# A decoder layer on eight cores: last output blocks by token halves, sums off GpSimd, four staging tiles

**Profile.** How to read it: one execution, slowest core, us unless ns; L and a number is a source line. 1 busy time by engine, 2 the same in 40 slices (tenths; PEclk the granted TensorE clock), 3 DMA queues, 4 the chain that set the end, 5 groups by cost and what they waited for, 6 DMA issues and landing times.

```text
span 2423.8 us, 53754 instructions; the slowest of 8 cores (2412.3 to 2423.8 us)
## 1 busy us (share of the span) xinstructions
PE 2252.1 (93%) x19732; PEld 1078.4 (44%) x19732; DVE 1055.5 (44%) x1671; ACT 1575.1 (65%) x1395; POOL 532.4 (22%) x895
## 2 busy tenths in 40 slices
PE   8898898999999798999999999999999999999895
PEld 3443444444444343444544444444444444444342
DVE  4746455455544433433244244324424422444533
ACT  2255867777777775776777777677777777762211
POOL 0432322312212211320230131013013101402301
PEclk9999999999999899999999999999999999999997
DMA  7975765866768757357345645635563563554542
GB/s 180 194 183 134 198 155 154 200 159 168 191 138 178 172 153 184 110 153 212 113 143 175 175 122 160 188 114 151 165 179 110 170 187 110 150 176 135 158 145 91
DMA packets 230141, 383.77 MB, mean 158 GB/s; under 512 B 35072, under 2 KB 156160, under 8 KB 227840
## 3 DMA queue, kind: packets, MB, share of 16 engines
q1 hardware_dynamic: 194032, 295.87, 42.0%
q0 software_dynamic: 35424, 84.34, 16.8%
q10 hardware_dynamic: 432, 0.11, 0.0%
HBM read 350.19 MB, written 72.02 MB: 174 GB/s over the span
## 4 chain that ended last, share of the span: by engine, by line
PE 71%; ACT 11%; DVE 6%; issue 6%; DMA 3%; POOL 2%; SPq 1%; DVEq 0%; ACTq 0%; POOLq 0%
PE pbig L473 71%; ACT s_pt L1325 5%; DVE s_tmp L1090 1%; ACT s_sq L592 1%; DMA s_winKV<-w_in 1%; ACT L489 1%; DVE s_vst L767 1%; DMA s_at<-attn_s 1%; ACT s_pt L1330 1%; POOL s_pt L1334 1%; DMA conv_s<-s_cvst 1%; SPq L438 1%; DVE s_x L1092 1%; DMA s_qr<-q_s 1%; ACT s_rstd L489 1%
## 5 line engine op out<-in xcount | busy, mean ns | idle before, releaser
L1325 ACT ACTIVATE s_pt<-pbig,s_bias 128x2048 bf16<-128x2048 f32 x512 | 1006.3, 1965 | 424.2 <-PE pbig L473 409.8
L473 PE MATMUL pbig<-s_h,s_wr 128*128 128x512 bf16 x2816 | 671.1, 382 | 17.8 <-DVE s_sa L1157 17.6
L473 PEld LDWEIGHTS pbig<-s_h,s_wr 128*128 128x128 bf16 x2816 | 253.5, 98 | 379.1 <-issue 123.7
L473 PEld LDWEIGHTS pbig<-s_vr,s_pt 128*128 128x128 bf16 x8832 | 345.4, 98 | 160.0 <-issue 38.5
L473 PE MATMUL pbig<-s_vr,s_pt 128*128 128x65 bf16 x8832 | 366.5, 194 | 17.1 <-DVE s_atok L1365 8.2
L473 PE MATMUL pbig<-s_qr,s_kr 64*128 64x512 bf16 x1024 | 309.5, 382 | 48.7 <-ACT s_pt L1325 32.0
L1157 DVE SCALAR_TENSOR_TENSOR s_sa<-s_th,pbig 128x512 f32<-128x512 f32 x176 | 120.9, 687 | 492.2 <-ACT s_th L1156 429.8
L473 PE MATMUL pbig<-s_qw,s_kr 64*128 64x512 bf16 x1024 | 310.8, 384 | 0.0
L1334 POOL TENSOR_SCALAR_AFFINE_SELECT s_pt<-s_pt 128x128 bf16<-128x128 bf16 x256 | 90.0, 352 | 837.8 <-ACT s_pt L1330 790.4
L473 PE MATMUL pbig<-s_actA,s_wr 128*128 128x512 bf16 x1024 | 254.6, 382 | 1.6 <-DVE s_sa L1157 1.1
L514 POOL TENSOR_TENSOR s_ssA<-s_ssA,s_sqr 128x512 f32<-128x512 f32 x98 | 131.8, 1345 | 462.2 <-ACT s_sqr L507 458.6
(11 more groups left out here) (170 smaller groups left out, 2311.4 us busy)
## 6 DMA issues: line engine op xcount, KB each, us to landing
s_wr<-wg_b SPq DMA_DIRECT2D x88, 512.0 KB, 4.0
s_wr<-wu_b SPq DMA_DIRECT2D x88, 512.0 KB, 4.5
s_wr<-wd_b SPq DMA_DIRECT2D x128, 352.0 KB, 3.2
s_vr<-v_s SPq DMA_DIRECT2D x288, 130.0 KB, 3.5
s_kr<-k_s SPq DMA_DIRECT2D x448, 64.0 KB, 3.8
s_xs<-xT POOLq DMA_DIRECT2D x48, 512.0 KB, 7.6
s_u<-u_s POOLq DMA_DIRECT2D x32, 540.0 KB, 11.9
s_x<-xT POOLq DMA_DIRECT2D x32, 512.0 KB, 6.0
```

The lines of the kernel that those rows point to most:

```text
L473: P.op("pe", lambda e: e.matmul(out, lhsT=lhsT, rhs=rhs, start=start, stop=stop, **kw), reads=reads, writes=[wkey])
L1325: P.op("act", lambda e: e.activation(out=p[:], in_=pbig[:, 0:4, :], func=AF.Exp, bias=bias[:, c, h:h + 1], scale=1.0), reads=bk + bias.key ...
```

**Old kernel.**

| | before |
|---|---|
| measured | 2428.17 us median of 2 (2427.61 to 2428.73) |
| the profiled execution | 2425.35 us, span 2423.8 us on its slowest core |
| spans of the 8 cores | 2412.3 to 2423.8 us |
| TensorE busy | 2252.1 us, 93% |
| ScalarE, VectorE, GpSimd busy | 65%, 44%, 22% |
| mean TensorE clock granted | 0.977 to 0.983 of full speed |
| 921 to 932 us | TensorE busy 3.40 of 11 us, clock 0.66 |
| 2240 to 2300 us | TensorE busy 50.40 of 60 us, clock 0.92 |
| 2400 to 2424 us | TensorE busy 0.92 us, VectorE 11.92 us |

**Task.**

```python
for l in range(DEPTH):                                # DEPTH = 1; x is 4 x 8192 x 1024
    h = rmsnorm(x, g_mix_pre[l])
    proj = h @ w_in[l]
    a_val, a_gate, q, k, v, f_logit = jnp.split(proj, splits, axis=-1)
    u = a_val * jax.nn.sigmoid(a_gate)
    u = causal_depthwise_conv(u, conv_w[l], conv_b[l])          # width 31, 512 channels
    conv_out = jax.nn.silu(layernorm(u, conv_ln_g[l], conv_ln_b[l]))
    log_f = jax.nn.log_sigmoid(f_logit + b_forget[l])
    attn = forgetting_attention(heads(q), heads(k), heads(v), log_f.transpose(0, 2, 1))
    mix = jnp.concatenate([conv_out, attn_out], axis=-1) @ w_out[l]
    x = x + rmsnorm(mix, g_mix_post[l])
    h = rmsnorm(x, g_ffn_pre[l])
    y = (jax.nn.silu(h @ w_gate[l]) * (h @ w_up[l])) @ w_down[l]  # 1024 -> 2816 -> 1024
    x = x + rmsnorm(y, g_ffn_post[l])
```

**Modification.** Six edits. The last chunk's convolution output is staged in four tiles (two of them the idle `ust` pair), where it was two, and the flush of earlier stores falls away. The first chunk's residual is formed by VectorE alone, where GpSimd took two of eight blocks. For the last chunk, the residual operations come every tick and the squares go as eight bf16 tiles into eight matmuls, where they were summed on GpSimd. The sums of squares of the FFN output of the last two chunks run on VectorE. The closing norm of the chunk before is placed after the second FFN group in the last chunk (before: the first), and in all chunks its operations are spaced every 3 ticks and its stores every 6. Output blocks 5, 6 and 7 of the last chunk are computed for tokens 0 to 255 and then for 256 to 511; the norm, the residual and the stores of the first half are placed within the second half's blocks, and a one-element Ln is put in at output block 1.

```diff
@@ -816,7 +816,7 @@
 
         def steps(cb):
             A, AK = acc[:, cb, :], [acc.keys[cb]]
-            L, C = m2, cvst[cb % 2]
+            L, C = m2, (cvst if cb < 2 or j < NOWN - 1 else ust)[cb % 2]
 
             def one():
                 P.op("dve", lambda e: e.tensor_tensor(out=A, in0=A, in1=mean[:], op=ALU.subtract), reads=AK + mean.keys, writes=AK)
@@ -829,7 +829,7 @@
                      reads=AK + vecs.keys, writes=AK)
 
             def three():
-                if cb >= 2:
+                if cb >= 2 and j < NOWN - 1:
                     flush("cvst")
                 P.op("dve", lambda e: e.scalar_tensor_tensor(out=C[:], in0=L[:], scalar=1.0, in1=A, op0=ALU.add, op1=ALU.mult),
                      reads=AK + L.keys, writes=C.keys)
@@ -1124,18 +1124,22 @@
         b = bank()
         yield from stats(*((sq, 8, b) if j == 0 else (hlA, 2, b)))
         norm_tail(b, rstd, 1.0 / D)
+        def square(k):
+            return (lambda: P.op("act", lambda e: e.activation(out=sq[:, k, :], in_=X[:, k, :], func=AF.Square), reads=[X.keys[k]], writes=[sq.keys[k]])), [X.keys[k]], "act"
+
         if j == 0:
             def first(ob):
-                eng, T = ("pool", ssV) if ob > 5 else ("dve", tmp[ob % 2])
+                T = tmp[ob % 2]
 
                 def f():
-                    P.op(eng, lambda e: e.tensor_tensor(out=T[:], in0=mix[:, ob, :], in1=rstd[:], op=ALU.mult), reads=[mix.keys[ob]] + rstd.keys, writes=T.keys)
-                    P.op(eng, lambda e: e.tensor_tensor(out=X[:, ob, :], in0=T[:], in1=X[:, ob, :], op=ALU.add), reads=T.keys + [X.keys[ob]], writes=[X.keys[ob]])
+                    P.op("dve", lambda e: e.tensor_tensor(out=T[:], in0=mix[:, ob, :], in1=rstd[:], op=ALU.mult), reads=[mix.keys[ob]] + rstd.keys, writes=T.keys)
+                    P.op("dve", lambda e: e.tensor_tensor(out=X[:, ob, :], in0=T[:], in1=X[:, ob, :], op=ALU.add), reads=T.keys + [X.keys[ob]], writes=[X.keys[ob]])
                 return f
-
-            def square(k):
-                return (lambda: P.op("act", lambda e: e.activation(out=sq[:, k, :], in_=X[:, k, :], func=AF.Square), reads=[X.keys[k]], writes=[sq.keys[k]])), [X.keys[k]], "act"
-            defer("x1", [first(ob) for ob in (0, 6, 1, 2, 7, 3, 4, 5)], 1)
+            defer("x1", [first(ob) for ob in range(8)], 1)
+            defer("x1", [square(k) for k in range(8)], 4)
+            return
+        if j == NOWN - 1:
+            defer("x1", [resid(mix, V_GPOST, X, ob) for ob in range(8)], 2)
             defer("x1", [square(k) for k in range(8)], 4)
             return
         defer("x1", [resid(mix, V_GPOST, X, ob) for ob in range(8)], 2, 2)
@@ -1144,7 +1148,7 @@
     def A3(j):
         flush("x1")
         b = bank()
-        yield from stats(*((sq, 8, b) if j == 0 else (hlA, 2, b)))
+        yield from stats(*((sq, 8, b) if j in (0, NOWN - 1) else (hlA, 2, b)))
         norm_tail(b, rstd, 1.0 / D)
         defer("h2", [scale_by(x1[j % 2], V_GFPRE, rstd, h2, k) for k in range(8)], 2)
 
@@ -1168,6 +1172,54 @@
             yield from up_block(Wg, Wu, fg * 2 + f2, f2)
         w_use[0] += 2
         w_pump()
+
+    def final():
+        J, X, hw = NOWN - 1, x1[(NOWN - 1) % 2], CH // 2
+        W = [wr[(w_use[0] + n) % NWR] for n in range(6)]
+        R = (rstd, ssA)
+        fbk = iter((5, 6, 7, 0, 1, 2, 3, 5))
+
+        def block(p, n, mid=None):
+            b, ob, c = next(fbk), 5 + n, slice(p * hw, p * hw + hw)
+            for h in range(2):
+                for f in range(11):
+                    ff = h * 11 + f
+                    mm(pb[b][:, 0:hw], W[2 * n + h][:, f * 128:(f + 1) * 128], actT(ff)[:, c], ff == 0, ff == NFB - 1, W[2 * n + h].keys + [actK(ff)], PB(b))
+                    if ff % 4 == 3:
+                        yield 2 * MM
+                if mid and h == 0:
+                    mid()
+            P.op("act", lambda e: e.activation(out=sq[:, 3 * p + n, 0:hw], in_=pb[b][:, 0:hw], func=AF.Square), reads=[PB(b)], writes=[sq.keys[3 * p + n]])
+            P.op("dve", lambda e: e.tensor_scalar(out=mix[:, ob, c], in0=pb[b][:, 0:hw], scalar1=V(V_GFPOST + ob), scalar2=None, op0=ALU.mult),
+                 reads=[PB(b)] + vecs.keys, writes=[mix.keys[ob]])
+            yield 3 * MM
+
+        def total(p):
+            b, c, r = next(fbk), slice(p * hw, p * hw + hw), R[p]
+            rows_ = [(hlA[:, 0, c], hlA.keys[0]), (hlA[:, 1, c], hlA.keys[1]), *((sq[:, 3 * p + m, 0:hw], sq.keys[3 * p + m]) for m in range(3))]
+            for n, (t, key) in enumerate(rows_):
+                mm(pb[b][:, 0:hw], ones_bf[:], t, n == 0, n == 4, ones_bf.keys + [key], PB(b))
+            norm_tail(b, r, 1.0 / D, hw)
+
+        def close(p):
+            c, r = slice(p * hw, p * hw + hw), R[p]
+            for ob in range(8):
+                T, o, ok = tmp[ob % 2], (mix if p else X)[:, ob, c], (mix if p else X).keys[ob]
+                P.op("dve", lambda e, ob=ob, T=T: e.tensor_tensor(out=T[:, 0:hw], in0=mix[:, ob, c], in1=r[:, 0:hw], op=ALU.mult),
+                     reads=[mix.keys[ob]] + r.keys, writes=T.keys)
+                P.op("dve", lambda e, ob=ob, T=T, o=o: e.tensor_tensor(out=o, in0=T[:, 0:hw], in1=X[:, ob, c], op=ALU.add),
+                     reads=T.keys + [X.keys[ob]], writes=[ok])
+                if ob % 2:
+                    Y = mix if p else X
+                    st("sp", yT_d[J, :, ob - 1:ob + 1, c], Y[:, ob - 1:ob + 1, c], Y.keys[ob - 1:ob + 1], [("y", J, p, ob)], (X.name, "o", 4 * p + ob // 2))
+
+        for n in range(3):
+            yield from block(0, n)
+        yield from block(1, 0, lambda: (total(0), close(0)))
+        yield from block(1, 1)
+        yield from block(1, 2)
+        total(1)
+        close(1)
 
     def down_ob(j, ob):
         W = [wr[(w_use[0] + h) % NWR] for h in range(2)]
@@ -1184,11 +1236,11 @@
         if j == NOWN - 1:
             P.op("dve", lambda e: e.tensor_scalar(out=mix[:, ob, :], in0=pb[b][:], scalar1=V(V_GFPOST + ob), scalar2=None, op0=ALU.mult),
                  reads=[PB(b)] + vecs.keys, writes=[mix.keys[ob]])
-            eng = "dve" if ob > 4 else "pool"
-            defer("sqy", list(sq_pair(mix, ob, ob == 0, ssV, b, eng)) + [lambda: split(ssV, hlA, eng)] * (ob == 7))
+            defer("sqy", list(sq_pair(mix, ob, ob == 0, ssV, b, "dve")) + [lambda: split(ssV, hlA, "dve")] * (ob == 4))
             return
+        eng = "dve" if j == NOWN - 2 else "pool"
         P.op("dve", lambda e: e.tensor_copy(out=mix[:, ob, :], in_=pb[b][:]), reads=[PB(b)], writes=[mix.keys[ob]])
-        defer("sqy", gated(sq_pair(mix, ob, ob == 0, ssV), mix, ob) + [lambda: split(ssV, hlA)] * (ob == 7))
+        defer("sqy", gated(sq_pair(mix, ob, ob == 0, ssV, None, eng), mix, ob) + [lambda: split(ssV, hlA, eng)] * (ob == 7))
 
     def N2(j):
         X = x1[j % 2]
@@ -1199,19 +1251,9 @@
 
         def out(g):
             return lambda: st("sp", yT_d[j, :, 2 * g:2 * g + 2, :], X[:, 2 * g:2 * g + 2, :], X.keys[2 * g:2 * g + 2], [("y", j, g)], (X.name, g))
-        if j == NOWN - 1:
-            for n, ob in enumerate((0, 6, 1, 2, 7, 3, 4, 5)):
-                eng, T = ("pool", sqr[n // 4]) if ob > 5 else ("dve", tmp[ob % 2])
-                P.op(eng, lambda e, ob=ob, T=T: e.tensor_tensor(out=T[:], in0=mix[:, ob, :], in1=rstd[:], op=ALU.mult),
-                     reads=[mix.keys[ob]] + rstd.keys, writes=T.keys)
-                P.op(eng, lambda e, ob=ob, T=T: e.tensor_tensor(out=X[:, ob, :], in0=T[:], in1=X[:, ob, :], op=ALU.add),
-                     reads=T.keys + [X.keys[ob]], writes=[X.keys[ob]])
-            for ob in (0, 1, 2, 6, 3, 4, 7, 5):
-                st("sp", yT_d[j, :, ob:ob + 1, :], X[:, ob:ob + 1, :], X.keys[ob:ob + 1], [("y", j, ob)], (X.name, "o", ob))
-            return
         r = [resid(mix, V_GFPOST, X, ob) for ob in range(8)]
-        defer("n2", r, 2)
-        defer("n2", [out(g) for g in range(4)], 7, 2)
+        defer("n2", r, 2, 3)
+        defer("n2", [out(g) for g in range(4)], 7, 6)
 
     def f_stream():
         yield ("need", 0)
@@ -1233,7 +1275,7 @@
             flush("h2")
             for fg in range(NFG):
                 yield from up_group(fg)
-                if fg == 0 and j > 0:
+                if fg == (0 if nxt else 1) and j > 0:
                     yield from N2(j - 1)
                 if j == 0:
                     if fg == 0:
@@ -1259,8 +1301,13 @@
                     yield from A2(j + 1)
                 if nxt and ob == 5:
                     yield from A3(j + 1)
+                if not nxt and ob == 5:
+                    flush("sqy")
+                    yield from final()
+                    break
+                if not nxt and ob == 1:
+                    P.op("act", lambda e: e.activation(out=rec[0][:, 0:1], in_=epsb[:], func=AF.Ln), reads=epsb.keys, writes=rec[0].keys)
                 yield from down_ob(j, ob)
-        yield from N2(NOWN - 1)
 
 
```

**Effect.** New time over old: 0.9854, so faster.

The changed kernel took 2394.92 us median of 11 runs (lowest 2390.08), the kernel before 2427.95 us of 10 beside it. The ratio is 0.9854, with a 95% interval of 0.9843 to 0.9866: about 35 us off, or 2392 us from the 2427 us of before. The medians include some runs in which the cores of one die ran at a lower clock; the ratios, and the times given for the experiments, leave those out.

The account below looks back on a forecast made before the run. TensorE, busy 93% of the span, was taken to bound the kernel. Terms of minus 6, 4.5, 6, 1.5 and 8.5 us summed to about minus 26.5, so 2402 us, range 2394 to 2412.

Parts of the forecast that it names:

- the tail: Behind the last matmul: last three output blocks by halves, table load gone from the chain, last VectorE operation near 25.5; minus 8.5 us.
- the forecast's way to the slower side: Half-width matmuls expose weight loads, 98 ns on 66 more, 6.5 us; a reordered attention stage loses too, ending at 2435 us.
- the closing norm in the last chunk: Last FFN chunk: previous chunk's norm later and paced; 3.08 us stall, slowed matmuls and a 1.48 us stall go; minus 6.
- the norm before the last FFN: Before the last FFN chunk: bf16 squares into eight matmuls remove TensorE's 4.28 us wait for a GpSimd sum; minus 4.5 us.
- four staging tiles, minus 6: Last convolution norm: VectorE's 8.21 us stand and TensorE's 7.21 go; loads behind may give 1 to 2 us back.
- small waits elsewhere: Away from the other terms' places: paced norms and the VectorE-only first residual take small waits; minus 1.5 us.

**Why the prediction was right or wrong.**

**The main cause, outright.** The forecast was a gain of 26.5 us; the measured gain was about 35, a ratio of 0.9854. TensorE, busy 93% of the span, lost time to stops that operations on slower engines made, and to the slower matmuls behind them; the change removed them at the last chunk and thinned them in the middle. The edits of the last chunk alone, in the kernel before, shortened the stages from the end of chunk 6's up projections on by 20.7 us, and the mean span of the 8 cores by 19.9 of the 34.7 us that the whole change gave. Pacing the closing norms alone gave 7.7 us of mean span, VectorE alone for the first residual 4.6, four staging tiles alone 3.1. These four add up to 35.3. That is one profile of each; by the times of all their runs the four give about 20, 10, 8 and 5 us, 43 in sum, with intervals of 2 to 4 us to either side on the last three (the first has two runs and no interval). How far the parts overlap stays open.

**Right: the tail.** The prediction computed the last three output blocks by halves of the tokens, and gave 25.5 us from the first of them to the last VectorE operation, and a gain of 8.5. It took 25.4 us, and the stage lost 8.6. The matmuls on 256 tokens hid their weight loads: a block of 22 began 2.40 us after the one before it, against 4.75 for a whole one. So the forecast's way to the slower side, exposed weight loads of 98 ns, did not come about. The first half's close held VectorE until 17.4 us (17.5 forecast), and closing pairs took 0.86 us, as estimated. With the one-element Ln that loads the table early left out, the tail was 1.5 us longer. On the switch the Trainium skill, page "ScalarE: Activation LUTs", section "What ACT_TABLE_LOAD costs", states about 1283 ns for the load; the trace shows 1.28 us, with the early Ln left out and in the kernel before.

**Right: the closing norm in the last chunk.** Moving it later and pacing it was to give 6 us; the stage of the last FFN lost 6.1, the same with the last chunk's edits alone. TensorE's waits in it fell from 4.7 to 0.5 us and its busy time from 74.1 to 72.3, as the prediction had it: the stops go, and the slow matmuls behind them. Whether the place or the pacing did it was not tested.

**Right in mechanism, small in size: the norm before the last FFN.** Eight bf16 squares in place of a GpSimd sum were to give 4.5 us, for a stop of 4.28; the stage lost 6.4. On the slowest cores of the two profiles, TensorE stood or worked on sums for 5.85 us before (2253.27 to 2259.12) and for 1.73 us after (2237.48 to 2239.21), and the next 16 matmuls took 5.32 us before and 3.62 after: gains of 4.1 and 1.7, of the 6.0 that lie between these two cores. The term left out the second stop, 0.6 us, between the two matmuls on the sums, and their slow clock. With chunk 6's sums of squares put back on GpSimd the stage stayed at 44.9 us, so the squares in bf16 did it.

**Wrong: four staging tiles, minus 6.** The step said that VectorE's stand for a store, and TensorE's 7.21 us stop behind it, go, and that the loads behind give back 1 to 2 us. The stand went. But in the changed kernel TensorE waited 1.8 to 6.1 us on the 8 cores, 3.7 on the mean, for the load of chunk 1's convolution output. The program issues this load behind the last store, and it came 0.4 us after it on every core; then it took 5.6 to 9.9 us to land, where it had taken 4.1 to 6.3 when it came later. Issued just before the stores were two weight loads of 512 KB, and on the slowest core a store issued at 908.40 landed only after 13.7 us, just behind them. The stop was also smaller than its price on most cores: 4.4 to 7.2 us, 5.9 on the mean, and 7.21 was the slowest core's. The tiles alone shortened their stage by 1.9 us and the mean span by 3.1. With the first use of the load moved behind one more FFN group the wait went away, but the stage got only 0.7 us shorter, as the wait for the exponentials grew from 3.1 to 7.0 us.

**Wrong: paced norms and the first residual, "small waits elsewhere", minus 1.5.** This failed step is why the time lies below the range: alone the two gave 7.7 and 4.6 us of mean span, with ratios of 0.9958 and 0.9967. The term had no row behind it. The cost did not stand in TensorE's waits for the FFN's own VectorE operation, which were 5.1 us between the FFNs of chunks 1 and 5 with and without the pacing. It stood under other names: in that stage the pacing took 2.3 us off the waits for the exponentials, 1.5 off those for `s_atok`, the small VectorE operation that frees the attention's accumulator, and 2.5 off TensorE's busy time for the same matmuls. At one such place a residual pair ahead of `s_atok` made a stop of 2.42 us (0.95 with the pacing), with eight matmuls behind it at 2.61 us (1.90). At another VectorE's backlog stretched GpSimd's masks from 1.82 to 2.78 us. And in the first residual GpSimd's two blocks stretched VectorE's operations from 0.69 to 1.57 us, which held the squares, and through ScalarE's order the exponentials: TensorE waited 2.95 us in place of 0.97, and the next eight matmuls took 3.60 us in place of 1.90. What of the pacing's gain is due to a changed order of TensorE's work stays open; and the gain of the first residual in its own stage varied between 0.1 and 4.7 us over the profiles of the four kernels that share it, as waits for loads of keys and for a store came in its place.

By profile the errors are minus 3 on the tiles, plus 2 on the norm and plus 11 on the last two, plus 10 in sum; the mean span missed the forecast by 8.

**What to carry to other kernels.**

When a slow engine's queue holds both bulk work with time to spare and small operations that free a buffer for the busiest engine, spread the bulk work out; look for its cost in every wait whose releaser sits in that queue, not only in waits on the bulk work itself. Before adding buffers to remove a wait for a store, look at what the program issues behind that store in the same queue: here a load came next, and TensorE then waited for the load, which came due behind other transfers. A tail of matmul, norm and store gets shorter by splitting it in tokens as long as the halved matmuls still hide their weight loads (here 34 us became 25.4, with the table load gone too), and its length can be summed beforehand from rows: here to 0.1 us.

**What the runs showed of the hardware.**

VectorE and GpSimd slow each other, in both directions: with a GpSimd `TENSOR_TENSOR` beside it a VectorE `TENSOR_TENSOR` on f32 tiles took 1.57 us in place of 0.69, and GpSimd's bias subtraction took 0.89 us in place of 0.37 beside VectorE's residuals, which kept their 0.68 and 0.75 us. The Trainium skill, page "SBUF — State Buffer", section "Who interferes with whom", says that a VectorE instruction with two SBUF inputs contends with a GpSimd instruction that reads SBUF, and that one of them waits for the other. The trace agrees in that the VectorE operations in both pairs have two SBUF inputs; the stretch was 0.88 us beside a neighbour of 1.53, so not the neighbour's whole length.

A short stop can cost more than itself. Behind the 4.28 us one the next 16 matmuls took 5.32 us in place of 3.62; behind the 2.42 us one, eight took 2.61 in place of 1.90; behind one of 1.48 us, eight kept 1.89. From 2240 to 2300 us the granted clock was 0.92 with stops of 4.28 and 3.08 us, and 1.00 without. Such a mean mixes stretches at full speed, the 2.4 GHz level, with stretches at half, the 1.2 GHz level: it was 1.00 from 2250 to 2253 us, before the 4.28 us stop, 0.70 from 2253 to 2260 and 0.74 from 2260 to 2265.

A small transfer behind large ones lands late. On the slowest core of the changed kernel a store of 128 KB took 3.6 us from issue to landing at 899.09, and 13.7 us at 908.40, behind two weight loads of 512 KB issued at 906.48 and 907.97 that landed at 920.3 and 921.6; the two stores issued 4.8 and 7.2 us after it landed within 0.6 us of it.
